# The first branch's gate products, with their weights, ahead of the projections of the differential attention

## The chip, the cores and the metric

The kernel runs on one NeuronCore of one Trainium2 chip. The metric is the device time of one execution in microseconds. Before the change it is 3617.7 us, the median of three runs (3614.82 to 3622.82).

## What is computed

Two batches of token rows (256 and 512 rows, 768 in all) go through two layers with the same weights. A layer has a token mixer and a feed-forward part. This is the mixer, cut to what matters here:

```python
xn = rms_norm(x, norm1_g)
proj = xn @ w_in          # 1024 -> 3*3*384 (A) + 3*512 + 16 (B) + 3*512 (C) + 3*1024 (gates)
# A: dilated window attention on normed, rotated q and k;   o_a (384 wide)
# B: bidirectional mLSTM on conv(b_c), with gates b_g;       o_b (512 wide)
# C: differential attention on normed, rotated q and k;     o_c (512 wide)
gates = sigmoid(gate_pre)                     # three gates of 1024 columns
mixed = gates[0] * (o_a @ w_a) + gates[1] * (o_b @ w_b) + gates[2] * (o_c @ w_c)
x = x + mixed @ w_out
hg, hu = split(rms_norm(x, norm2_g) @ w_ffn_in, 2)
return x + (silu(hg) * hu) @ w_ffn_out
```

## The kernel before

Every matrix product with a weight is made of three TensorE products (high by high, high by low, low by high), because weights and activations are split in two float32r parts. A weight chunk comes in sub-chunks of 512 KB: SyncE loads one into `wraw` (3 slots), ScalarE copies it into `wh` (L1000), VectorE subtracts into `wl` (L1259).

The mixer is one list of steps, `STEPS`, made ahead of time by `schedule()`. Every engine walks the whole list in its order and does its own part of each step, so the list is the order of TensorE, VectorE, ScalarE and GpSimd alike. Two lists are merged in it:

- The dense steps, in a fixed order. A `piece` is one chunk of 384 or 512 columns for one tile of 128 tokens: 24 matmuls. A `gate` step is 128 gate columns for half of the tokens (384): 24 matmuls too. `turn` steps transpose a branch's output for its product with `w_branch`; `branch` steps are those products.
- The side steps: the attention of A (`a_*`), then its merge (`a_merge`), then the mLSTM of B (`b_rows`, `b_gates`, four `b_scan`, `b_columns`, and for each of 8 units `b_conv`, `b_qk`, `b_decay`, `b_score`, `b_out`), then C (`c_fold`, and 24 rounds of `c_score`, `c_turn`, `c_out`). The units 0 to 3 of B have two tiles, the units 4 to 7 four; the rounds of C have two tiles, then four.

The planner takes the next side step when the dense work since the last one, by its own cost table (`dense_cost`: 5.2 for a piece of 512 columns, 3.9 for a gate step), reaches the side step's gap, and when the step named by `side_needs` is past. A dense step writes one of three PSUM banks in turn, and TensorE waits until the step three before has been read.

What the dense steps cost beside TensorE differs. A piece of C's q or k (chunks 13 and 14 before) is a "head" step: ScalarE squares it into a stage slot (L1044), VectorE sums (L1288), ScalarE makes the reciprocal root (L1004, L1005), VectorE scales, multiplies by the gain and rotates (L1294 to L1306). A piece of C's v is one ScalarE copy (L1051). A gate step is three ScalarE passes (L1009 to L1011) and no VectorE work. GpSimd stores every stage slot to DRAM (L768).

Before the change a layer's dense order is: A's nine chunks, B's conv columns, B's gate columns, B's v and o chunks (11, 12), C's q, k, v chunks (13, 14, 15), the 48 gate steps, the branch products. The side steps from A's merge to B's `b_columns` stand between the pieces 12 3 and 14 5; the first `b_qk` (L1811) follows piece 15 0. `b_columns` is 24 small transposes on TensorE (L1797) which wait for the fourth `b_scan` (L1452).

Of the kernel before, what the change touches and what calls it, by code (L numbers as in the profile page):

```python
# [25 lines left out]
P = 128  # L26
D = 1024
KD = D // P
DEPTH = 2
SEQS = ((0, 2), (2, 4))  # L30
NT = 6
# [23 lines left out]
COL_GATE = COL_C + 3 * C_W  # L55
# [9 lines left out]
def chunk_list():  # L65

    chunks = []
    for g in range(A_G):
        for part in range(3):
            col = part * A_G * A_W + g * A_W  # L70
            chunks.append(("a", [("in", 2 * j, 2, col, A_W) for j in range(4)]))
    chunks.append(("bc", [("in", 0, 8, COL_B + h * P, P) for h in range(B_H)]))
    chunks.append(("bg", [("in", 0, 8, COL_BG, 16)]))
    for i in (1, 2):
        chunks.append(("bvo", [("in", 2 * j, 2, COL_B + i * B_W, B_W) for j in range(4)]))
    for i in range(3):
        chunks.append(("c", [("in", 2 * j, 2, COL_C + i * C_W, C_W) for j in range(4)]))
    for i in range(6):
        chunks.append(("gate", [("in", 0, 8, COL_GATE + (4 * i + j) * P, P) for j in range(4)]))
    for b, parts in ((0, ((0, 1), (2, 3))), (1, (range(4),)), (2, (range(4),))):  # L80
        for part in parts:
            chunks.append(("branch", [("branch", *MIX_ROWS[b], 2 * j * P, 2 * P) for j in part]))
    for h in range(2):
        chunks.append(("out", [("wout", 2 * j, 2, h * 512, 512) for j in range(4)]))
    return chunks
# [1 line left out]

CHUNKS = chunk_list()
FIRST_SUB = [sum(len(s) for _, s in CHUNKS[:c]) for c in range(len(CHUNKS) + 1)]
C_BC, C_BG, C_BVO, C_C, C_GATE, C_BRANCH, C_OUT = 9, 10, 11, 13, 16, 22, 26  # L90
FFN_SUB0 = FIRST_SUB[-1]
WOUT = [(0, 0), (1, 0), (0, 1), (1, 1), (2, 0), (2, 1), (3, 0), (3, 1), (4, 0), (5, 0), (4, 1), (5, 1)]

# [1 line left out]
def chunk_of(s):  # L95

    kind = s[0]
    if kind == "piece":
        return s[1], None
    if kind == "bc":  # L100
        return C_BC, s[1]
    if kind == "bg":
        return C_BG, 0
    if kind == "gate":
        return C_GATE + (8 * s[1] + s[2]) // 4, s[2] % 4
    if kind == "branch":
        b, j = s[1], s[2] // 2
        return (C_BRANCH + j // 2, j % 2) if b == 0 else (C_BRANCH + 1 + b, j)
    if kind == "wout":
        return C_OUT + s[2], None  # L110
    return None, None
# [155 lines left out]
def side_needs(s):  # L267

    kind = s[0]
    if kind == "a_load":  # L270
        return ("piece", 3 * PREPS[s[1]][0] + 3, 1) if PREPS[s[1]][0] < 2 else ("bc", 1, 1)
    if kind == "b_rows":
        return ("piece", C_C, 0)
    if kind == "c_lambda":
        return ("gate", 0, 0, 1)
    return None


def schedule():
    steps = [("rms", 0), ("first", 0), ("first", 1), ("rms", 1), ("first", 2), ("first", 3), ("norm", 0), ("rms", 2),  # L280
             ("first", 4), ("first", 5), ("norm", 1), ("rms", 3), ("first", 6), ("first", 7)]
    for t in range(4):
        steps += [("piece", 0, t), ("norm", t + 2)] + ([("rms", t + 4)] if t < 2 else []) + [("piece", 1, t)]
    steps += [("piece", 0, 4), ("piece", 0, 5), ("piece", 1, 4), ("piece", 1, 5)]
    dense = [("piece", 2, t) for t in range(NT)] + [("piece", c, t) for c in range(3, 9) for t in range(NT)]
    dense += [("bc", h, q) for h in range(B_H) for q in range(2)] + [("bg", q) for q in range(2)]
    dense += [("piece", c, t) for c in range(C_BVO, C_GATE) for t in range(NT)]
    dense += [("gate", b, d, q) for b in range(3) for d in range(KD) for q in range(2)]
    for d in range(KD):
        dense += [("branch", 0, d, q) for q in range(2)]  # L290
        if d < NT:
            dense.append(("turn", 1, d))
        if d + 2 < NT:
            dense.append(("turn_load", 1, d + 2))
    dense += [("branch", 1, d, q) for d in range(KD) for q in range(2)]
    dense += [("branch", 2, d, q) for q in range(2) for d in range(KD)]
    side, gone, since = side_order(), set(), 0
    late = [("turn_load", 2, 0), ("turn_load", 2, 1)]
    for t in range(NT):
        late += [("turn", 2, t)] + ([("turn_load", 2, t + 2)] if t + 2 < NT else [])  # L300
    loaded_at = {}
    while dense or side or late:
        if late:
            kind, _, t = late[0]
            free = ("turn", 1, NT - 1) in gone and ("c_norm", t) in gone
            if kind == "turn":
                free = free and ("branch", 0, KD - 1, 1) in gone and (
                    len(steps) >= loaded_at[t] + 4 or not side and not dense)
                free = free or (not side and dense[0] == ("branch", 2, 0, 0))
            if free:  # L310
                if kind == "turn_load":
                    loaded_at[t] = len(steps)
                steps.append(late.pop(0))
                gone.add(steps[-1])
                continue
        ready = bool(side) and (side_needs(side[0][0]) is None or side_needs(side[0][0]) in gone)
        d = dense[0] if dense else None
        blocked = d is None or (d[0] == "branch" and ("turn", d[1], NT - 1) not in gone) or (
            d[0] == "turn" and ("b_out", len(B_UNITS) - 1) not in gone)
        if ready and (blocked or since + ROUND * dense_cost(d) * (side[0][1] > 0) >= side[0][1]):  # L320
            step, gap = side.pop(0)
            if gap:
                since = 0
        else:
            assert not blocked, side[0]
            step = dense.pop(0)
            since += dense_cost(step)
        steps.append(step)
        gone.add(step)
    done = 0  # L330
    for i, (t, h) in enumerate(WOUT):
        steps.append(("wout", t, h))
        if (t, h) == (5, 0):
            steps.append(("ffn_split",))
        if done < NT and i >= WOUT.index((done, 1)):
            steps.append(("rms", NT + done))
            if done:
                steps.append(("norm", NT + done - 1))
            done += 1
    steps += [("rms", NT + t) for t in range(done, NT)] + [("norm", 2 * NT - 1)]  # L340
    return steps
# [11 lines left out]
STAGE = {s: m for m, s in enumerate(STAGED)}  # L353
# [41 lines left out]
def build(nc, io):  # L395
    ctx = ExitStack()
    with ctx:
# [240 lines left out]
        with nc.Fori(0, DEPTH) as layer:  # L638
            with nc.Block() as block:
# [95 lines left out]
                def _(pool):  # L735
# [183 lines left out]
                    for step in STEPS:  # L919
# [20 lines left out]
                        elif kind == "b_columns":  # L940
# [3 lines left out]
                            pool.dma_start(b_w[:, 1, :, :], io["b_wk"][layer].rearrange("h d e -> d h e")  # L944
                                           ).then_inc(b_win, 16)
                            pool.dma_start(b_hg, io["b_hn_g"][layer].partition_broadcast(P)).then_inc(b_win, 16)
                            wait_stage(STAGE["piece", C_C - 1, NT - 1])
                            load_conv(0)
                            load_vo(0)
                        elif kind == "b_conv" and step[1] + 1 < len(B_UNITS):  # L950
                            load_conv(step[1] + 1)
                        elif kind == "b_out":
                            u = step[1]
                            s, h = B_UNITS[u]
                            t0, n = SEQS[s]
                            pool.wait_ge(b_fin, u + 1)
                            pool.dma_start(o_tok[0, t0 * P:(t0 + n) * P, h * P:(h + 1) * P].rearrange(
                                "(t p) e -> p t e", p=P), b_o[:, 0:n, :]).then_inc(b_store, 16)
                            if u + 1 < len(B_UNITS):
                                load_vo(u + 1)  # L960
                        elif kind == "c_lambda":
                            wait_stage(STAGE["piece", C_GATE - 1, NT - 1])
                            load_c(0)
                        elif kind == "c_fold":
                            p = step[1]
                            if p + 1 < NT and C_PREPS[p + 1][0] == C_PREPS[p][0]:
                                load_c(p + 1)
                        elif kind == "c_norm":
                            p = step[1]
                            s, t = C_PREPS[p]  # L970
                            r0 = (SEQS[s][0] + t) * P
                            pool.wait_ge(co_n, p + 1)
                            pool.dma_start(o_tok[1, r0:r0 + P, :], c_o).then_inc(c_store, 16)
                            if p == SEQS[0][1] - 1:
                                load_c(p + 1)
                        elif kind == "turn_load":
                            load_turn(*step[1:])
# [1005 lines left out]
```

## Time and profile before

| | us |
|---|---|
| median of 3 runs | 3617.7 |
| the profiled execution, its own time | 3621.54 |
| its span in the profile | 3619.9 |
| TensorE busy (matmuls) | 3258.0 (90%) |
| VectorE busy | 1596.1 (44%) |
| ScalarE busy | 1164.2 (32%) |
| GpSimd busy | 483.8 (13%) |

The profile holds one execution. Its two layers are alike: `b_columns` stands at 597.3 us and at 2399.2 us. Names in the rows: PE is the matmul side of TensorE, DVE is VectorE, ACT is ScalarE, POOL is GpSimd; L1797 is line 1797 of the kernel; a name in square brackets is what ended the idle time before the instruction.

### The profile page before, as it was taken

What the parts mean: (1) busy time and instruction counts of PE and PEld (TensorE: products, weight loads), DVE (VectorE), ACT (ScalarE), POOL (GpSimd) and SP (SyncE); (2) the same over time, 40 slices, a digit from 0 to 9 for tenths busy, and PEclk for the clock granted to TensorE, in tenths of its full rate; (3) what the DMA queues carried; (4) which work ended last, traced back from release to release, by engine and by line L of the source; (5) the groups of instructions that cost most, each with busy time, mean ns of one, the idle gap of its engine ahead of it and who ended that gap; (6) DMA issues with size and microseconds to landing.
All of it is one profiled execution on the core that took longest, in us unless ns stands there. A gap on an engine that the chain in (4) does not pass through costs nothing. (4 is left out here: it accounts for less than half of the span.)

```text
span 3619.9 us, 45917 instructions
## 1 busy us (share of the span) xinstructions
PE 3258.0 (90%) x17716; PEld 2952.0 (82%) x17716; DVE 1596.1 (44%) x3321; ACT 1164.2 (32%) x2456; POOL 483.8 (13%) x854
## 2 busy tenths in 40 slices
PE   6899988998876999999978899879988779999998
PEld 6789876887766799999878898768877668999997
DVE  5345256453345334434453442564434453344434
ACT  4334423554422221111143334235553222121111
POOL 0111311211233000000001114112112220000000
PEclk9899998999997999999988999999999979999999
DMA  3434433333455122112043344333335551222111
GB/s 128 132 98 132 129 126 98 112 91 99 145 141 162 47 70 70 54 50 70 30 131 96 104 132 126 125 101 105 94 100 156 131 169 35 66 70 70 54 50 64
DMA packets 273050, 358.60 MB, mean 99 GB/s; under 512 B 27128, under 2 KB 209592, under 8 KB 272856
## 3 DMA queue, kind: packets, MB, share of 16 engines
q1 hardware_dynamic: 214520, 182.59, 17.0%
q0 software_dynamic: 58336, 173.45, 15.5%
q8 instruction: 118, 1.93, 0.2%
q14 instruction: 76, 0.62, 0.1%
HBM read 261.27 MB, written 94.69 MB: 98 GB/s over the span
## 5 line engine op out<-in xcount | busy, mean ns | idle before, releaser
L1648 PE MATMUL ps<-wh,xh 128*128 128x384 f32 (+1 forms) x1536 | 579.3, 377 | 19.3 <-DVE wl L1259 6.6
L1649 PE MATMUL ps<-wl,xh 128*128 128x384 f32 (+1 forms) x1536 | 563.8, 367 | 0.0
L1650 PE MATMUL ps<-wh,xl 128*128 128x384 f32 (+1 forms) x1536 | 563.7, 367 | 0.0
L1259 DVE TENSOR_TENSOR wl<-wraw,wh 128x1024 fp32r<-128x1024 f32 (+2 forms) x210 | 232.3, 1111 | 429.0 <-ACT wh L1000 429.0
L1648 PE MATMUL ps<-xh,wh 128*128 128x384 f32 (+1 forms) x1056 | 374.0, 354 | 38.2 <-DVE ol L1345 14.9
L1718 PE MATMUL ps<-xh,wh 128*128 128x384 f32 x1408 | 361.1, 337 | 20.1 <-DVE arena L1635 15.3
L1649 PE MATMUL ps<-xl,wh 128*128 128x384 f32 (+1 forms) x1056 | 360.3, 341 | 0.0
L1650 PE MATMUL ps<-xh,wl 128*128 128x384 f32 (+1 forms) x1056 | 360.2, 341 | 0.0
L1718 PE MATMUL ps<-xl,wh 128*128 128x384 f32 x1408 | 359.0, 336 | 0.0
L1718 PE MATMUL ps<-xh,wl 128*128 128x384 f32 x1408 | 358.8, 335 | 0.0
L1648 PEld LDWEIGHTS ps<-wh,xh 128*128 128x128 f32 x1536 | 299.0, 195 | 55.1 <-DVE ol L1345 7.1
L1650 PEld LDWEIGHTS ps<-wh,xl 128*128 128x128 f32 x1536 | 297.3, 194 | 28.2
L1649 PEld LDWEIGHTS ps<-wl,xh 128*128 128x128 f32 x1536 | 298.7, 194 | 25.8
L1608 DVE SCALAR_TENSOR_TENSOR arena<-arena,ps 128x768 f32<-128x768 f32 x44 | 42.0, 954 | 600.5 <-ACT arena L1221 600.5
L1718 PEld LDWEIGHTS ps<-xh,wh 128*128 128x128 f32 x1408 | 254.0, 189 | 28.4 <-issue 20.4
L1718 PEld LDWEIGHTS ps<-xh,wl 128*128 128x128 f32 x1408 | 255.3, 189 | 0.0
L1718 PEld LDWEIGHTS ps<-xl,wh 128*128 128x128 f32 x1408 | 255.3, 189 | 0.0
L1648 PEld LDWEIGHTS ps<-xh,wh 128*128 128x128 f32 (+1 forms) x1056 | 200.5, 190 | 57.0 <-DVE ol L1345 15.6
L1221 ACT ACTIVATE arena<-ps 128x768 f32<-128x768 f32 x44 | 35.8, 813 | 614.4 <-PE ps L1718 614.4
L768 POOL DMA_DIRECT2D qkv_a<-stage x108 | 59.2, 548 | 1231.8 <-DVE stage L1306 1093.5
L1000 ACT ACTIVATE wh<-wraw 128x1024 fp32r<-128x1024 f32 (+2 forms) x210 | 199.9, 959 | 40.1 <-DMA wraw<-in_w_in 28.9
L1650 PE MATMUL ps<-wh,ol 128*128 128x512 f32 x528 | 206.0, 390 | 0.0
(211 smaller groups left out, 5315.8 us busy)
## 6 DMA issues: line engine op xcount, KB each, us to landing
wraw<-in_w_in SPq DMA_DIRECT2D x96, 512.0 KB, 4.1
wraw<-in_w_ffn_in SPq DMA_DIRECT2D x88, 512.0 KB, 4.0
wraw<-in_w_in SPq DMA_DIRECT2D x72, 384.0 KB, 3.4
wraw<-in_w_ffn_out SPq DMA_DIRECT2D x44, 512.0 KB, 3.4
qkv_a<-stage POOLq DMA_DIRECT2D x108, 192.0 KB, 2.2
gate_t<-stage POOLq DMA_DIRECT2D x96, 192.0 KB, 2.2
stage<-gate_t POOLq DMA_DIRECT2D x96, 192.0 KB, 2.8
mix_t<-stage POOLq DMA_DIRECT2D x64, 192.0 KB, 3.8
```

Source lines behind the costliest of these rows:

```text
L768: pool.dma_start(dst, src).then_inc(stored[m % SLOTS], 16)
L1000: act.activation(wh[:, half, j, 0:w], wraw[:, n % RAW, 0:w], ACT.Copy).then_inc(w_hi, 1)
L1221: act.activation(f_e[:, ft, :].rearrange("p (h n) -> p h n", h=2), ps[:, 4 * ft:4 * ft + 2, 0:HALF_TOK], ACT.Tanh, scale=0.5).then_inc(f_e ...
L1259: dve.tensor_tensor(wl[:, half, j, 0:w], wraw[:, n % RAW, 0:w], wh[:, half, j, 0:w].bitcast(F32), ALU.subtract).then_inc(w_lo, 1)
L1608: fch.link(dve.scalar_tensor_tensor(e2, e2, 1.0, ps[:, 4 * ft:4 * ft + 2, 0:HALF_TOK], ALU.add, ALU.mult))
L1648: pe.matmul(out, ah, bh, start=first, stop=False)
L1649: pe.matmul(out, ah, bl, start=False, stop=False)
L1650: return pe.matmul(out, al, bh, start=False, stop=last)
L1718: mm = pe.matmul(pair[0:cols, q, 0:HALF_TOK], w[:, half, j, sl_], v[:, k, q * HALF_TOK:(q + 1) * HALF_TOK], start=(k == 0 and w is wh and ...
```

## The change

The six gate chunks (two for each branch) were after C's three chunks. The two of the first branch's gate now stand ahead of them, in the list of weight chunks and in the dense order. So the chunk numbers of C become 15, 16, 17, and those of the gates (13, 14, 18, 19, 20, 21). Three places follow: `b_rows` needs only B's gate columns, `c_lambda` needs C's last piece, and the two waits of GpSimd name the chunks by their new numbers. No instruction is added or removed.

```diff
     for i in (1, 2):
         chunks.append(("bvo", [("in", 2 * j, 2, COL_B + i * B_W, B_W) for j in range(4)]))
+    gates = [("gate", [("in", 0, 8, COL_GATE + (4 * i + j) * P, P) for j in range(4)]) for i in range(6)]
+    chunks += gates[0:2]
     for i in range(3):
         chunks.append(("c", [("in", 2 * j, 2, COL_C + i * C_W, C_W) for j in range(4)]))
-    for i in range(6):
-        chunks.append(("gate", [("in", 0, 8, COL_GATE + (4 * i + j) * P, P) for j in range(4)]))
+    chunks += gates[2:6]
...
-C_BC, C_BG, C_BVO, C_C, C_GATE, C_BRANCH, C_OUT = 9, 10, 11, 13, 16, 22, 26
+C_BC, C_BG, C_BVO, C_C, C_BRANCH, C_OUT = 9, 10, 11, 15, 22, 26
+C_GATE = (13, 14, 18, 19, 20, 21)
...
-        return C_GATE + (8 * s[1] + s[2]) // 4, s[2] % 4
+        return C_GATE[(8 * s[1] + s[2]) // 4], s[2] % 4
...
     if kind == "b_rows":
-        return ("piece", C_C, 0)
+        return ("bg", 1)
     if kind == "c_lambda":
-        return ("gate", 0, 0, 1)
+        return ("piece", C_C + 2, NT - 1)
...
-    dense += [("piece", c, t) for c in range(C_BVO, C_GATE) for t in range(NT)]
-    dense += [("gate", b, d, q) for b in range(3) for d in range(KD) for q in range(2)]
+    dense += [("piece", c, t) for c in range(C_BVO, C_BVO + 2) for t in range(NT)]
+    dense += [("gate", 0, d, q) for d in range(KD) for q in range(2)]
+    dense += [("piece", c, t) for c in range(C_C, C_C + 3) for t in range(NT)]
+    dense += [("gate", b, d, q) for b in (1, 2) for d in range(KD) for q in range(2)]
...
-                            wait_stage(STAGE["piece", C_C - 1, NT - 1])
+                            wait_stage(STAGE["piece", C_BVO + 1, NT - 1])
...
-                            wait_stage(STAGE["piece", C_GATE - 1, NT - 1])
+                            wait_stage(STAGE["piece", C_C + 2, NT - 1])
```

## Rows read from the trace of the kernel before

**Rows 1.** The page's first part: busy time, share, instructions of each engine.

```profile
PE 3258.0 (90%) x17716; PEld 2952.0 (82%) x17716; DVE 1596.1 (44%) x3321; ACT 1164.2 (32%) x2456; POOL 483.8 (13%) x854
```

**Rows 2.** TensorE's waits, 510 to 614 us: total, times, longest.

```profile
PE ps L1797 <- DVE arena L1452: 16.3, 1, 16.3
PE ps L1648 <- DVE ol L1345: 3.1, 2, 2.7
```

**Rows 3.** Stretches: length, PE, PEld, DVE, ACT, POOL busy, PEclk, DMA share, GB/s.

```profile
532.00:540.00 8.00, 7.70 (x23) 6.13 (x24) 6.70 (x20) 1.59 (x5) 0.00 (x0) 0.64 0.31 98
614.00:700.00 86.00, 86.00 (x440) 74.82 (x438) 42.50 (x115) 49.46 (x113) 19.19 (x32) 1.00 0.38 114
```

**Rows 4.** Timeline of TensorE: start, duration, what, idle before in brackets.

```profile
510.21 0.49 PE L1700 MATMUL ps<-ident,arena 128*128 128x128 f32 x3
...
516.01 0.49 PE L1700 MATMUL ps<-ident,arena 128*128 128x128 f32 x3
...
597.32 2.72 PE L1797 MATMUL ps<-ident,arena 4*128 4x4 f32 x24 [16.26 <-DVE arena L1452]
...
613.76 1.03 PE L1811 MATMUL ps<-arena 128*128 128x256 f32 x4
...
634.50 1.03 PE L1811 MATMUL ps<-arena 128*128 128x256 f32 x4
...
677.24 0.45 PE L1648 MATMUL ps<-xh,wh 128*128 128x384 f32 x1
...
685.67 0.59 PE L1832 MATMUL ps<-arena 128*128 128x256 f32 x2
```

**Rows 5.** Timeline of VectorE: a head, a weight split and a scan.

```profile
573.29 0.67 DVE L1288 TENSOR_REDUCE head_s<-stage 128x8 f32<-128x512 f32 x1
...
576.83 1.22 DVE L1259 TENSOR_TENSOR wl<-wraw,wh 128x1024 fp32r<-128x1024 f32 x1
577.97 1.21 DVE L1448 TENSOR_TENSOR_SCAN arena<-arena 4x512 f32<-4x512 f32 x1
...
582.22 0.67 DVE L1288 TENSOR_REDUCE head_s<-stage 128x8 f32<-128x512 f32 x1
```

**Rows 6.** Timeline of VectorE: the start of `b_gates`.

```profile
556.84 2.07 DVE L1426 TENSOR_SCALAR arena<-arena,gate_bias 4x768 f32<-4x768 f32 x4
```

**Rows 7.** Timeline of ScalarE: `b_gates`, a unit's last decay, a gate step, a weight split.

```profile
560.72 1.49 ACT L1109 ACTIVATE arena<-arena 4x1536 f32<-4x1536 f32 x1 [6.71 <-DVE arena L1429]
...
620.00 0.35 ACT L1148 ACTIVATE arena<-ps,arena 128x128 f32<-128x128 f32 x1
...
654.22 0.49 ACT L1009 ACTIVATE stage<-ps 128x384 f32<-128x384 f32 x1 [0.75 <-PE ps L1650]
...
655.73 1.04 ACT L1000 ACTIVATE wh<-wraw 128x1024 fp32r<-128x1024 f32 x1
```

**Rows 8.** Timeline of VectorE: one two-tile unit (decay, conv, score, out).

```profile
617.65 0.88 DVE L1484 TENSOR_TENSOR arena<-ps,masks 128x128 f32<-128x128 f32 x4
...
621.59 0.43 DVE L1475 TENSOR_TENSOR arena<-arena 128x256 f32<-128x256 f32 x1 [1.52 <-ACT arena L1011]
...
624.33 0.42 DVE L1495 TENSOR_TENSOR arena<-ps,arena 128x256 f32<-128x256 f32 x1
...
629.24 0.16 DVE L1509 COPY unit_s<-ps 128x4 f32<-128x4 f32 x1 [3.76 <-PE ps L1847]
...
633.69 0.43 DVE L1529 TENSOR_TENSOR arena<-arena 128x256 f32<-128x256 f32 x1
```

**Rows 9.** Timeline of TensorE: rounds of C beside and after the branch products.

```profile
1061.73 1.13 PE L1870 MATMUL ps<-arena 64*128 64x512 f32 x4
...
1064.09 0.42 PE L1648 MATMUL ps<-xh,wh 128*128 128x384 f32 x1
...
1098.38 2.08 PE L1870 MATMUL ps<-arena 64*128 64x512 f32 x4 [3.60 <-ACT arena L1176]
...
1107.09 2.08 PE L1870 MATMUL ps<-arena 64*128 64x512 f32 x4 [3.89 <-ACT arena L1176]
```

## The prediction

> **What bounds the kernel now.** I read the page first. TensorE is busy for 90% of the span, twice VectorE [rows 1], and no instruction is added or removed. So the change can only move TensorE's idle time. The view of TensorE's waits over the stretch from A's merge to the first `b_qk` shows one wait that towers over the rest: 16.3 us ahead of `b_columns`, for the fourth scan on VectorE, with 3.1 us of bank waits before it [rows 2]. The stretch after it, where the mLSTM units stand beside C's v pieces and the first gate steps, has TensorE busy for all of its 86 us at a granted clock of 1.00 [rows 3]. So one stretch is held up by VectorE and the next one has room, on VectorE above all (42.5 us of 86 [rows 3]). The change swaps what stands beside them: the heads of C (much VectorE work) leave the first stretch and enter the second.
>
> The timelines then give the sizes. A piece of 512 columns takes TensorE 5.5 us (two turns are 5.80 apart, a turn being 0.25); two gate steps take 8.43, one 4.2; one two-tile unit, `b_qk` to `b_qk`, takes 20.74 with three pieces, so its own TensorE work is 20.74 - 16.5 = 4.2 [rows 4]. On VectorE a head is 3.5 us from its reduction to the split after it (573.29 to 576.83), a weight split 1.1, a scan over 512 tokens 4.25 (577.97 to 582.22) and one over 256, by length, 2.5 [rows 5]. On ScalarE a gate step is 1.5 us (654.22 to 655.73) and a split 1.0 [rows 7].
>
> **The first stretch** (per layer; times are those of the first one). Before, from `turn` 0 1 at 510.21 to the first `b_qk` at 613.76 there are 103.55 us [rows 4], with 13 pieces: 71.5. So 32.0 us are not dense work: turns, columns, and idle.
>
> After, worked out from the code for both orders: two gate steps follow each turn, the turns keep their places against the merges. A pair with its turn is 8.7, so `turn` 0 5 falls at 510.4 + 4 x 8.7 = 545.2. VectorE has only a merge and a split in such a pair, and no head, so the 3.1 us of bank waits [rows 2] go. Then come eight gate steps, 33.6 us: TensorE is at `b_columns` at 578.9. Where is the fourth scan? `b_gates` on VectorE follows the split of gate step 0 4 0 (TensorE 549.6, ScalarE 1.5 + 1.0, VectorE 1.1: 553.3). It takes 2.07 and an operation of about 1.8, up to ScalarE at 560.72 - 556.84 = 3.9 [rows 6, 7]: 557.2. ScalarE then has two passes of 1.49 [rows 7]: 560.2. In list order follow gate step 0 5 0 and its split (560.2 + 1.5 + 1.0 + 1.1 = 563.8), a subtraction of about 1.7 and scan 0 (568.1). The split of 0 6 0 has to wait for TensorE (566.3 + 1.5 + 1.0 + 1.1 = 569.9), then scans 1 and 2 (576.7), the split of 0 7 0 (ScalarE 577.3, VectorE 578.4), scan 3: 582.7. TensorE waits about 4 us instead of 16.3. From `b_columns` to the first `b_qk` stand two pieces, as before, and the same loads on GpSimd (they wait for `b_columns` itself), so I take the same 613.76 - 597.32 = 16.4 [rows 4]: `b_qk` 0 at 582.7 + 16.4 = 599.1. That is 88.9 us for 16 gate steps and 2 pieces (78.2), so 10.7 not dense. **Gain 32.0 - 10.7 = 21.3 us.** Bounds: 23 if the wait at `b_columns` is under 2.5, 17 if GpSimd's loads for `b_gates` come 4 us late.
>
> **The second stretch.** After, `b_qk` 0 to `b_qk` 4 hold 12 pieces of C, of which nine are heads. The list puts three in each unit: one ahead of `b_score`, one with a split ahead of `b_out`, one with a split ahead of the next `b_qk`. VectorE's cycle, from one `b_decay`:
>
> - decay, conv and its wait for ScalarE: 4.4 (617.65 to 621.59 and 0.43 [rows 8]); the square of the next head hides but 0.1; head 3.5; score 1.1 (624.33 to about 625.5 [rows 8]): at 9.2
> - meanwhile ScalarE's last decay ends 620.35 - 617.65 = 2.7 after the start [rows 7, 8], TensorE scores (0.7) and does its piece (5.5): at 8.9, squared at 9.5. VectorE waits 0.3 for it
> - head 3.5, split 1.1, `b_out` 4.9 (629.24 to 634.12 [rows 8]), head 3.5, split 1.1: at 23.6 to 24.0
>
> TensorE's own need is 3 x 5.5 + 4.2 = 20.7. Every engine walks one list, so TensorE waits for VectorE at each `b_score` (the decays), 2.8 us by this layout, and a little at `b_out` and `b_qk`. Behind TensorE's wait stands the next head's piece, on which VectorE waits in turn. So what TensorE loses there comes back in VectorE's cycle.
>
> Whether it loses more than the wait is the disputed cost. An idle time of 2.7 us [rows 2] stands ahead of a stretch of 8 us at a granted clock of 0.64 [rows 3], between the levels of 2.4 and 1.2 GHz, in which a piece took 8.25 instead of 5.7. So a short wait can cost up to 2.5 us again. From below: nothing, cycle 24.0. From above: 2 us in each cycle, 26. I take 25, as the first idle times that fall in a cycle are of the size of the one seen. Sum: the first unit's decay is late, since the two heads ahead of it wait for `b_conv` 0 (loads), starting at about 606.9; three cycles of 25; then conv of a four-tile unit, head, score, TensorE's out and one piece, about 17: `b_qk` 4 at 699. Need: 12 x 5.5 + 4 x 4.2 = 82.8. **Loss 699 - 599.1 - 82.8 = 17 us** (14 without clock loss, 20 with 2 us a cycle), where before there is none [rows 3]. If VectorE's room were enough, it would be 2.7.
>
> The Trainium skill (TensorE: Matmul & The Clock Gate, "HAM oscillation — how this bites in real kernels") says that a kernel pays the clock's fall again at every idle gap between its bursts of matmuls, not once. By that rule this change, which makes some seven gaps of 3 us out of one of 16, costs the 20 of the upper bound; by the waits alone it costs 14. The row of 0.64 speaks for the rule, and the sum above takes the middle.
>
> **The four-tile units.** Two of them have one piece between decay and score (5.5) where they had two gate steps (8.4). TensorE comes 2.9 earlier, which it needs only if ScalarE's decays are done. 0 to 2 x 2.9 a layer; I take **2.5**.
>
> **The rounds of C.** The planner counts 3.9 for a gate step and 5.2 for a piece; the shifted order leaves each round of C one dense step later. Where rounds 22 and 23 stood behind the last product of branch 1 (with 21 after it), now 21 does too. A round beside branch products takes TensorE 1064.09 - 1061.73 = 2.4; behind them, one chain of TensorE, VectorE and ScalarE, it takes 1107.09 - 1098.38 = 8.7 [rows 9]. **Loss 6.3**; bounds 4 (the mixing on VectorE has run dry sooner) to 8.
>
> Moved without cost: the weight loads on SyncE and their splits, same count and spacing; the stores on GpSimd (gate steps need fewer waits than heads); C's loads, still behind the last unit of B.
>
> **Sum** per layer: -21.3 + 17 + 2.5 + 6.3 = +4.5; two layers +9. The profiled execution (3621.5) would be 3630.5; the median is 3.8 below it, so 3617.7 + 9 = 3626.7, say 3627. What a measurement can tell from no change is 0.2%, 7.2 us.
>
> **Rivals.**
>
> - *VectorE has room (faster).* In the units' stretch it is busy for half of the time [rows 3], and nine heads and six splits add 38 us to about 100. If heads fit between the units' waits, the second loss is 2.7 or so: -21.3 + 4 + 2.5 + 6.3 = -8.5 a layer, 3601. It decides if VectorE's cycle is under 20.7; I add 24, so the rows speak against it. The Trainium skill (Perfetto Trace Analysis, "Optimization Strategy") says that interleaving stretches with different busiest engines may pay; that is this rival. Chance 0.18.
> - *No clock loss, equal sums.* Cycle 24.0, loss 14: +1.5 a layer, 3621. TensorE would have to keep its clock through waits of 2.8 us. Chance 0.27.
> - *The forecast*: cycle of 25 to 26, +4 to +7.5 a layer, 3625 to 3633. Chance 0.40.
> - *The scan wait stays (slower by more).* Scan 3 stands behind splits which wait for gate steps on ScalarE; if `b_gates` comes late (its four loads are behind GpSimd's stores), TensorE still waits 10 or more: 6 us less gain, +10.5 a layer, 3639. Chance 0.11.
> - *It does nothing*: the first stretch's idle time does not shrink, since it is the scan chain alone. Then +20 a layer, 3658. Against it: three heads and the waits of 7 us between scans go. Chance 0.04.
>
> **How the numbers follow.** The likeliest is 3627, its own range 3622 to 3634. Leaving out the last rival, half of the one before, and the far end of the first: 3603 to 3642. Faster by over 0.2% (under 3610.5): the first rival and a little of the second, 0.20. Slower by over 0.2% (above 3624.9): the last two and three quarters of the forecast, and a part of the second's spread, 0.50. Between: 0.30.
>
> **What would show it.** `b_columns` waits about 4 us, not 16, at about 583; no bank waits between the turns; the first `b_qk` near 599; waits of 2 to 3 us at `b_score` (L1832) of the units 0 to 3 on VectorE or on ScalarE behind it; two-tile units 24 to 26 apart instead of 20.7; granted clock under 1.00 there; one more round of C, 8.7 apart, ahead of the last turns. A units' stretch with no waits makes the prediction wrong towards faster; an unchanged wait at `b_columns`, towards slower.

## The result, and the profile after

The changed kernel takes 3605.27 us (median of 6 runs, 3600.2 to 3607.37), beside 3618.22 us of the kernel before on the same chip (6 runs, 3612.48 to 3622.82). The ratio is 0.9963, its 95% interval 0.995 to 0.9976: 9 to 18 us faster, a gain. The forecast was 3627, slower. The profiled execution took 3606.51 us with a span of 3604.9, 15.0 under the span before.

The page after, its first part, answers to [rows 1]:

```profile
PE 3249.8 (90%) x17716; PEld 2945.5 (82%) x17716; DVE 1598.8 (44%) x3321; ACT 1165.6 (32%) x2456; POOL 483.3 (13%) x854
```

The instructions are the same, and yet TensorE is busy for 8.2 us less; the other 6.8 of the 15.0 us are idle time. With the same matmuls, fewer busy us mean a higher granted clock: its mean over the span is 0.960 where it was 0.952. The prediction said that only idle time can move, though its own sum counts clock losses. TensorE's timeline of the first layer after, at the places of [rows 4]:

```profile
511.58 0.49 PE L1704 MATMUL ps<-ident,arena 128*128 128x128 f32 x3
...
584.01 2.72 PE L1801 MATMUL ps<-ident,arena 4*128 4x4 f32 x24 [4.04 <-DVE arena L1456]
...
599.52 1.02 PE L1815 MATMUL ps<-arena 128*128 128x256 f32 x4
...
625.71 1.10 PE L1815 MATMUL ps<-arena 128*128 128x256 f32 x4 [0.78 <-DVE arena L1523]
...
650.02 1.10 PE L1815 MATMUL ps<-arena 128*128 128x256 f32 x4 [0.74 <-DVE arena L1523]
...
674.30 1.10 PE L1815 MATMUL ps<-arena 128*128 128x256 f32 x4 [0.71 <-DVE arena L1523]
...
699.00 1.88 PE L1815 MATMUL ps<-arena 128*128 128x512 f32 x4
```

The wait at `b_columns` is 4.04 us instead of 16.26 [rows 4]. The first `b_qk` stands at 599.52 (forecast 599.1) and `b_qk` 4 at 699.00 (forecast 699). The units are 26.2, 24.3, 24.3 and 24.7 apart. Their waits, from 599 to 700 us, where the kernel before had none:

```profile
PE ps L1836 <- ACT arena L1152: 8.0, 4, 2.7
PE ps L1815 <- DVE arena L1523: 2.2, 3, 0.8
PE ps L1851 <- DVE arena L1500: 1.1, 1, 1.1
```

Two of the four waits at `b_score`, those of the units 2 and 3:

```profile
660.16 1.10 PE L1836 MATMUL ps<-arena 128*128 128x256 f32 x4 [2.33 <-ACT arena L1152]
...
684.45 1.10 PE L1836 MATMUL ps<-arena 128*128 128x256 f32 x4 [2.30 <-ACT arena L1152]
```

The stretches after, with the columns of [rows 3], first the two-tile units, then the four-tile units:

```profile
600.00:700.00 100.00, 88.68 (x386) 69.41 (x385) 72.91 (x191) 43.19 (x112) 16.84 (x28) 0.97 0.33 102
700.00:808.00 108.00, 106.32 (x539) 84.68 (x538) 54.67 (x125) 61.20 (x133) 16.75 (x27) 1.00 0.32 96
```

and the four-tile units of the kernel before:

```profile
697.00:811.00 114.00, 111.77 (x589) 93.75 (x588) 54.35 (x127) 69.18 (x150) 18.85 (x30) 0.99 0.32 96
```

Inside the two-tile units the clock is low in two places only, from 610.0 us and from 627.8 us. It is at 1.00 after the wait at 660.16:

```profile
610.00:614.50 4.50, 4.50 (x13) 3.62 (x14) 2.69 (x5) 3.11 (x9) 0.40 (x1) 0.62 0.21 64
627.80:631.50 3.70, 3.70 (x10) 2.94 (x10) 2.99 (x7) 2.00 (x5) 2.13 (x3) 0.55 0.24 73
660.00:675.00 15.00, 14.13 (x67) 11.62 (x68) 10.60 (x28) 5.78 (x15) 1.64 (x3) 1.00 0.30 90
```

In the four-tile units, TensorE's only waits before (697 to 811 us) and after (700 to 808 us), and the one place before where the clock is low:

```profile
PE ps L1847 <- DVE arena L1496: 2.2, 2, 1.1
...
PE ps L1836 <- ACT arena L1152: 1.7, 2, 0.8
...
701.20:705.00 3.80, 3.80 (x14) 3.80 (x14) 3.01 (x10) 2.83 (x9) 0.35 (x1) 0.55 0.83 245
```

Counted as the prediction counts (time that is not dense work, with 5.5 us for a piece and 4.2 for a gate step), the sum of a layer reads:

| term | forecast | layer 0 | layer 1 |
|---|---|---|---|
| first stretch, `turn` 0 1 to `b_qk` 0 | -21.3 | -22.3 | -21.5 |
| two-tile units, to `b_qk` 4 | +17 | +16.0 | +15.7 |
| four-tile units, to the end of `b_out` 7 | +2.5 | -2.1 | -1.7 |
| from there to branch 2, rounds of C in it | +6.3 | -1.2 | +0.9 |
| sum | +4.5 | -9.6 | -6.6 |

The rest of the kernel is 1.2 us longer in all, so -9.6 - 6.6 + 1.2 = -15.0, the difference of the spans. The first two terms came near the forecast. The last two did not: they were forecast 4.4 and 6.4 us a layer too high on average, some 22 of the 24 us by which the forecast of the profiled time (3630.5) missed 3606.5.

The last term has to be explained: there is indeed one more round of C behind branch 1's last product, and yet no time is lost. TensorE before, from that product to the first one of branch 2 (its second and third rounds, 1098.38 and 1107.09, are in [rows 9]):

```profile
1082.60 0.34 PE L1650 MATMUL ps<-xh,wl 128*128 128x384 f32 x1
1089.64 2.08 PE L1870 MATMUL ps<-arena 64*128 64x512 f32 x4 [6.70 <-ACT arena L1176]
...
1112.49 2.04 PE L1892 MATMUL ps<-arena 128*128 128x128 f32 x8 [2.27 <-DVE arena L1567]
...
1134.66 0.66 PE L1648 MATMUL ps<-oh,wh 128*128 128x384 f32 x1 [1.46 <-DVE ol L1345]
```

and after:

```profile
1073.12 0.34 PE L1654 MATMUL ps<-xh,wl 128*128 128x384 f32 x1
1080.08 2.08 PE L1874 MATMUL ps<-arena 64*128 64x512 f32 x4 [6.62 <-ACT arena L1180]
...
1088.89 2.06 PE L1874 MATMUL ps<-arena 64*128 64x512 f32 x4 [3.97 <-ACT arena L1180]
...
1094.04 1.13 PE L1874 MATMUL ps<-arena 64*128 64x512 f32 x4 [0.49 <-ACT arena L1180]
...
1102.76 2.08 PE L1874 MATMUL ps<-arena 64*128 64x512 f32 x4 [5.56 <-ACT arena L1180]
...
1126.46 0.66 PE L1652 MATMUL ps<-oh,wh 128*128 128x384 f32 x1 [1.46 <-DVE ol L1349]
```

That is 51.7 us with three rounds before and 53.0 with four after. The rounds start 8.8, 5.15 and 8.7 us apart. The 5.15 (1088.89 to 1094.04) is a round with nothing else in it; the first 8.8 holds mixing steps, the 8.7 a norm. And VectorE is still mixing when TensorE has finished the products: the last mixing step (L1325) starts at 1094.86 before and at 1085.37 after, 12 us behind the last product. The norm (L1571) comes behind it, at 1100.83 before:

```profile
1094.86 0.56 DVE L1325 TENSOR_TENSOR stage<-ps,stage 128x384 f32<-128x384 f32 x1 [3.00 <-DMA stage<-gate_t]
...
1100.83 0.69 DVE L1571 TENSOR_REDUCE unit_s<-arena 128x4 f32<-128x512 f32 x1 [0.70 <-ACT arena L1189]
```

GpSimd's queue shows what paces the mixing. Before:

```profile
1082.07 0.55 POOL L783 DMA_DIRECT2D stage<-gate_t  x1 [3.25 <-DMA mix_t<-stage]
1083.01 0.86 POOL L804 DMA_DIRECT2D mix_t<-stage  x1 [0.39 <-issue]
1087.64 0.55 POOL L783 DMA_DIRECT2D stage<-gate_t  x1 [3.77 <-DMA mix_t<-stage]
...
1107.97 0.84 POOL L973 DMA_DIRECT2D o_tok<-arena  x1
```

Each mixing step first loads the gate of three steps ahead, into the slot (of four) whose store has only just been issued. So the queue stands still for that store's landing, 3.3 to 3.8 us a step here, and the step's own store waits behind it. Norm 4's store, behind this queue, leaves at 1107.97, 4.4 us after its data were ready (L1577 ends at 1103.5), and VectorE's copy for round 20's `c_out` waits 3.4 us for it; after, it leaves at 1099.49 and VectorE does not wait for it. So the bare round added 5.15 us, and some 3.4 of them came back at this store. This gave the first theory: **the mixing sets this stretch, and rounds of C under it are nearly free.** Its rival: **the round costs what the prediction said, and something else gained as much.**

### The profile page after: what moved, and what is told of

The parts are those of the page before. It is cut to its first block and busy times, and to the rows that moved or that the text cites. A ratio compares the mean times of both kernels' runs of the same rounds, so it can differ in the third digit from the quotient of the medians.

```text
span 3604.9 us, 45917 instructions
## 1 busy us (share of the span) xinstructions
PE 3249.8 (90%) x17716; PEld 2945.5 (82%) x17716; DVE 1598.8 (44%) x3321; ACT 1165.6 (32%) x2456; POOL 483.3 (13%) x854
```

## The experiments

All are timed against the kernel before on the same chip. Edits are given against the kernel before or the changed one, as named.

**1 to 3: the rounds moved alone.** The gap of C's first `c_fold` in `c_order` (14) shifts the folds and rounds of C behind it as well, so these runs price that whole shift, of which the round behind branch 1 is one part:

```diff
-            order += [(("c_fold", p0 + t), GAP_C[0] if t else 14 - 5 * s)]
+            order += [(("c_fold", p0 + t), GAP_C[0] if t else 15 - 5 * s)]
```

Kernel before, gap 15, so that it too has four rounds behind branch 1:

> The kernel before, with the one planner gap ahead of the first fold of C raised from 14 to 15 (10 for the second sequence). The folds 2 to 5 and the rounds 8 to 22 of C then stand one or a few dense steps later, as they do in the changed kernel, and four rounds instead of three stand behind the last product of branch 1; the dense order is untouched. Theory 'price of the prediction' (a round behind the products costs 8.7 and gives 2.4 back): +6.3 a layer, 3618 + 12.6 = about 3631. Theory 'mixing queue' (the 8.7 held two mixing steps of branch 1, which GpSimd's queue paces at some 4.7 us each, and the round went in their shade; a round by itself is 5.15, and C's norm store gets out of that queue): 0 to +2 a layer less about 3, so 3612 to 3621.

Measured: 3621.61 us, ratio 1.0013 (1.0003 to 1.0023), +4.7 us (1 to 8). The price of the prediction was +12.6.

Changed kernel, gap 12, three rounds:

> The changed kernel with the same gap lowered from 14 to 12: the rounds of C one dense step earlier, three of them behind the last product of branch 1 as in the kernel before. Price of the prediction: 12.6 less than the changed kernel, about 3593. Mixing queue: within 4 of the changed kernel, 3601 to 3609.

Measured: 3603.29 us, 0.9968 (0.9956 to 0.998).

Changed kernel, gap 15, five rounds:

> The changed kernel with that gap at 15: five rounds of C behind the last product of branch 1. Price of the prediction: +12.6, 3618. Mixing queue: no mixing step is left to shade the fifth, so it costs a round by itself, 5.15 - 2.4 = 2.8 a layer: 3611.

Measured: 3605.07 us, 0.9967 (0.9955 to 0.9979). Three, four and five rounds cannot be told apart (0.9968, 0.9963, 0.9967); the 3611 that the mixing theory gave for the fifth round is missed too. The price of 12.6 is absent in both kernels; in the kernel before, 1 to 8 us of it remain.

**4 and 5: gate loads two steps ahead.** The same edit in the changed kernel and in the one before takes most of the queue's wait away: the slot that is loaded is then the one stored a whole step earlier.

```diff
-                            for i in range(GSLOTS - 1):
+                            for i in range(GSLOTS - 2):
                                 load_gate(i)
...
-                        if i + GSLOTS - 1 < len(MIXES):
-                            load_gate(i + GSLOTS - 1)
+                        if i + GSLOTS - 2 < len(MIXES):
+                            load_gate(i + GSLOTS - 2)
```

Changed kernel:

> The changed kernel with the gate loads of the mixing issued two steps ahead instead of three (GpSimd's load for step i+2 goes into the slot whose store was issued two steps ago, not one, so the queue waits less for a landing). Mixing queue: the 3.2 us waits of GpSimd for the store of the step before go, VectorE's waits for the gate tile shrink from 43 us a layer, and TensorE's bank waits beside the branch products (about 20 us a layer) with them: 8 to 20 us a layer less, 3565 to 3590. If C's rounds and not the mixing pace this part: within 4 of the changed kernel.

Measured: 3572.06 us, 0.988 (0.9864 to 0.9895). Kernel before:

> The kernel before with the gate loads of the mixing issued two steps ahead instead of three, so that with the changed kernel in that form (3572) the change can be weighed where the mixing queue no longer shades C's rounds. The traces put the change without the rounds at -8 a layer (-22 in the first stretch, +16 in the second, -2 in the four-tile units). Mixing queue theory: the shade is thinner, the moved round costs up to its own price, 5.15 - 2.4 = 2.8 a layer, so the change is worth 10 to 16 here: 3582 to 3588. Price of the prediction (+6.3 a layer whatever paces the rest): 3572 + 16 - 12.6 = about 3575.

Measured: 3571.17 us, 0.9871 (0.9856 to 0.9886). By the ratios the kernels gain 30 and 47 us, so the queue of the mixing is a cost of its own. GpSimd's waits of the kernel before, 950 to 1135 us:

```profile
POOL stage L783 <- DMA mix_t<-stage: 90.3, 30, 5.3
```

and with loads two ahead, 935 to 1106 us:

```profile
POOL stage L783 <- DMA mix_t<-stage: 21.7, 12, 3.7
```

But here my expectation missed: the change was to keep its gain, and it is worth nothing (0.988 against 0.9871, the intervals overlap). The traces show where it went. TensorE of the kernel before with loads two ahead:

```profile
1067.16 0.34 PE L1650 MATMUL ps<-xh,wl 128*128 128x384 f32 x1
1067.43 1.13 PE L1870 MATMUL ps<-arena 64*128 64x512 f32 x4
...
1072.30 1.13 PE L1870 MATMUL ps<-arena 64*128 64x512 f32 x4 [1.82 <-ACT arena L1176]
...
1081.03 2.08 PE L1870 MATMUL ps<-arena 64*128 64x512 f32 x4 [5.56 <-ACT arena L1176]
...
1105.19 0.66 PE L1648 MATMUL ps<-oh,wh 128*128 128x384 f32 x1 [1.46 <-DVE ol L1345]
```

and of the changed kernel with loads two ahead:

```profile
1058.03 0.34 PE L1654 MATMUL ps<-xh,wl 128*128 128x384 f32 x1
1058.30 1.13 PE L1874 MATMUL ps<-arena 64*128 64x512 f32 x4
...
1065.28 1.15 PE L1874 MATMUL ps<-arena 64*128 64x512 f32 x4 [4.37 <-ACT arena L1180]
...
1070.12 1.13 PE L1874 MATMUL ps<-arena 64*128 64x512 f32 x4
...
1078.72 2.08 PE L1874 MATMUL ps<-arena 64*128 64x512 f32 x4 [5.56 <-ACT arena L1180]
...
1102.31 0.66 PE L1652 MATMUL ps<-oh,wh 128*128 128x384 f32 x1 [1.46 <-DVE ol L1349]
```

The stretch is 37.7 us with three rounds and 43.9 with four (38.4 and 45.8 in layer 1). With the queue repaired, the last mixing step of the kernel before starts 1.6 us behind the last product (1068.72) and not 12, and the extra round costs 6.2 us here, 7.4 in layer 1. Counted from the end of `b_out` 7 to branch 2, as in the table above, the term of the rounds is +6.1 and +9.9, where the forecast had +6.3. The first three terms are -7.2 and -8.7 in this pair, so the rounds take all of it back. Runs 9 to 12 test this.

**6: heads beside the four-tile units.** Changed kernel, with the weight chunks and the dense steps in the order: the first branch's gate, v, half of the second's gate, q, k, the rest. The chunks' part:

```diff
-    chunks += gates[0:2]
-    for i in range(3):
-        chunks.append(("c", [("in", 2 * j, 2, COL_C + i * C_W, C_W) for j in range(4)]))
-    chunks += gates[2:6]
+    chunks.append(gates[0])
+    chunks.append(gates[1])
+    chunks.append(("c", [("in", 2 * j, 2, COL_C + 2 * C_W, C_W) for j in range(4)]))
+    chunks.append(gates[2])
+    chunks.append(("c", [("in", 2 * j, 2, COL_C + 0 * C_W, C_W) for j in range(4)]))
+    chunks.append(("c", [("in", 2 * j, 2, COL_C + 1 * C_W, C_W) for j in range(4)]))
+    chunks.append(gates[3])
+    chunks.append(gates[4])
+    chunks.append(gates[5])
...
```

> The changed kernel with another order of the chunks behind the first branch's gate: C's v, the first half of the second gate, C's q, C's k, the rest of the gates. The heads then stand beside the four-tile units, the two-tile units have v pieces and gate steps; C's rounds keep their dense steps exactly. Theory of the second stretch (VectorE's cycle of heads and a two-tile unit is longer than TensorE's): the waits at b_score of units 0 to 3 go, 12 to 15 a layer; beside four-tile units VectorE has 36 us per unit for 15 of its own work and four heads (14), so little comes back, 0 to 3: 3575 to 3585. Rival, that the waits come from the moved order as such (GpSimd's stores and loads of the units behind more stage stores): within 5 of the changed kernel, 3600 to 3610.

Measured: 3620.63 us, 1.0008 (0.9999 to 1.0017), a clear miss. The two-tile units do lose their waits at `b_score` (20.7, 18.8 and 21.8 apart, the last, where the heads begin, 24.6), but the heads only move the trouble. TensorE's largest wait from 600 to 815 us, and the four-tile stretch:

```profile
PE ps L1848 <- ACT arena L1164: 17.0, 4, 4.3
```

```profile
700.00:812.00 112.00, 99.23 (x453) 73.21 (x452) 74.06 (x177) 46.53 (x109) 13.41 (x21) 0.95 0.26 77
```

Each four-tile unit waits 4.3 us for its decays at `b_score`, and the granted clock of the stretch falls from 1.00 to 0.95. From `b_qk` 0 to the end of `b_out` 7 it takes 216.6 us, the changed kernel 208.1: 8.5 more a layer, enough for the 15 us by which this run is slower than the changed kernel.

**7 and 8: lighter heads.** In both kernels C's heads are made without gain and rotation; so they compute something else. What is left of a head is the reduction, the scaling and one short operation:

```diff
+                        if c >= 9:
+                            dve.tensor_scalar(dst[:, :, 0:ROT], dst[:, :, 0:ROT], 1.0, None, ALU.mult).then_inc(h_ready, 1)
+                            return
                         chain.link(dve.tensor_tensor(dst, dst, gain[:, q_k, :].unsqueeze(1).to_broadcast([P, n, HD]),
```

Changed kernel:

> The changed kernel with the gain and the rotation left out for the heads of C (one short operation in place of four and the gain), about 1.45 us of VectorE less for each of the 24 heads. That part of the computation is left out. If VectorE's cycle sets the second stretch: 24.3 - 4.4 = 19.9, below TensorE's 20.7, so 12 to 16 a layer less: 3573 to 3581. If not: 3600 to 3607.

Measured: 3577.43 us, 0.9892 (0.9876 to 0.9907). Kernel before:

> The kernel before with the same part left out. Five heads stand in the chain of the scans and some with the merges: the wait at b_columns falls from 16.3 to about 9, the bank waits ahead of it go (3, and some clock): 9 to 13 a layer less, 3591 to 3599. If the wait at b_columns is the scan chain alone: 3612 to 3618.

Measured: 3594.41 us, 0.9939 (0.9926 to 0.9953). TensorE's waits from 480 to 800 us at `b_columns` and `b_score`, in the changed kernel:

```profile
PE ps L1804 <- DVE arena L1459: 4.0, 1, 4.0
PE ps L1839 <- ACT arena L1152: 3.9, 5, 0.8
```

and in the kernel before:

```profile
PE ps L1800 <- DVE arena L1455: 11.4, 1, 11.4
```

In the changed kernel the two-tile units are 20.7, 21.7, 21.7 and 21.7 apart and their stretch takes 85.8 us instead of 99.5. In the kernel before the first stretch takes 91.4 us instead of 103.6. So VectorE's work in the heads sets the waits of the two-tile units, and a good part of the first stretch before; a wait of 11.4 us stays at `b_columns` there, with the lighter heads still in it.

What the clock adds can be read from the changed kernel. Its two-tile stretch is 99.5 - 82.8 = 16.7 us over the need. 11.3 of them are waits (8.0 + 2.2 + 1.1). The two places of low clock account for 3.4: 4.5 us at 0.62 and 3.7 at 0.55. The other 2.0 are not traced.

**9 to 12: the number of rounds, with loads two ahead.** Both edits above together, at other gaps. Changed kernel, gap 12, three rounds:

> Changed kernel, loads two ahead as in the run before at 3572.1 us, and the rounds of C one gap earlier, so that 3 of them stand behind branch 1's products instead of 4. In the traces with loads two ahead the stretch from the last product of branch 1 to the first of branch 2 took 43.9 us with 4 rounds and 37.7 with 3, 6.2 a layer: price theory (the round costs its full price once mixing no longer sets this stretch) 5.6 to 12.4 faster than 3572, so 3560 to 3566. Rival (the gain of the change is lost elsewhere, the rounds are still covered): 3569 to 3575.

Measured: 3559.58 us, 0.983 (0.9814 to 0.9847), 12.5 under the same kernel with four rounds (18 by the ratios). Gap 10, two rounds:

> The same with 2 rounds behind branch 1's products (two gaps earlier). Price theory: 11 to 25 faster than 3572, so 3547 to 3561, less what the rounds then cost ahead of branch 1's end, which could give back half. Rival (rounds covered): 3569 to 3578.

Measured: 3563.86 us, 0.9845 (0.9831 to 0.9858). Neither range held it. Kernel before, gap 12, two rounds:

> Kernel before with loads two ahead (3571.2) and its rounds one gap earlier: 2 behind branch 1 instead of 3. Price theory: 5.6 to 12.4 faster, 3559 to 3566. Rival (rounds covered): 3569 to 3573. Against the changed kernel with 3 rounds it should stay within 4 us, as at the gap of 14.

Measured: 3573.28 us, 0.9874 (0.9859 to 0.9889): no gain, where the price gave 3559 to 3566 and its rival 3569 to 3573; and 14 us from the changed kernel with three rounds, where 4 were expected. Gap 15, four rounds:

> Kernel before with loads two ahead and 4 rounds behind branch 1, as many as the changed kernel has at 3572.1. Price theory: 5.6 to 12.4 slower than 3571.2, 3577 to 3584, so that at an equal number of rounds the change is worth 5 to 12 us. Rival (rounds covered): 3571 to 3574, and the change is worth nothing at an equal number either.

Measured: 3590.28 us, 0.992 (0.9906 to 0.9933), 19 us slower than with three and above the 3577 to 3584 that were expected.

The stretch from branch 1's last product to branch 2's first one, layer 0 / layer 1, read from TensorE's timeline of all these runs:

| rounds behind branch 1 | 2 | 3 | 4 | 5 |
|---|---|---|---|---|
| before, loads three ahead | | 51.7 / 52.4 | 54.0 / 53.9 | |
| after, loads three ahead | | 50.8 / 52.0 | 53.0 / 51.8 | 52.9 / 52.0 |
| before, loads two ahead | 31.3 / 33.1 | 37.7 / 38.4 | 43.7 / 42.6 | |
| after, loads two ahead | 32.8 / 33.9 | 38.4 / 39.5 | 43.9 / 45.8 | |

With loads three ahead a round more costs -0.2 to 2.3 us here, with loads two ahead 4.2 to 6.4, near the 5.15 of the bare round. That decides between the theories for this stretch. It also settles the miss of runs 4 and 5: at an equal number of rounds and with loads two ahead the changed kernel is faster by 0.003 with two rounds (0.9845 against 0.9874) and by 0.004 with three (0.983 against 0.9871) and with four (0.988 against 0.992), the last two some 15 us, near the 8 us a layer that its first three terms give. As the change is made, it adds a round, and the round takes the 15 us back.

From three rounds to two the stretch shrinks by another 5 to 6 us, but the one ahead of it, from `b_out` 7 to branch 1's last product, grows by 3.6 to 7.7 (changed kernel 257.0 to 264.7, kernel before 261.0 to 264.6 in layer 0). Over both stretches, with loads two ahead, the fourth round costs 5.1 to 9.6 us a layer, but the third only -2.1 to 2.8; with loads three ahead the fourth costs -1.4 to 5.5. So the price holds for the fourth round and not for the third. The gap moves the earlier rounds too, and no run moves one round alone; what sets the stretch ahead stays open.

The lowest median is that of run 9: the change, the loads two ahead and the rounds one gap earlier, 3559.58 us.

## Why the prediction was wrong

- **What bounds the kernel: right.** No instruction changed, the wait at `b_columns` and the room in the units' stretch were the two sides of the change. Not only idle time moved, though: 8.2 of the 15.0 us are busy time.
- **The first stretch, -21.3: right** (-22.3 and -21.5). The scans stand behind splits and gate steps as laid out; the wait is 4.0 us, the bank waits are gone. [Rows 2] leave out two more of them, 1.5 and 0.7 us, so TensorE's waits from 510 us to `b_qk` 0 fell from 21.5 to 4.0. Run 8 shows the heads' part: with lighter ones this stretch was 12 us shorter.
- **The two-tile units, +17: right in the sum** (+16.0 and +15.7) **and in the wait, not in the clock's share.** The cycle of VectorE sets the pace, and TensorE waits 2.7, 0.7, 2.3 and 2.3 us at the four `b_score`. Ten heads stand there, not nine; the time was added up with ten. VectorE's decays start at 607.1, 633.0, 657.3 and 681.6 us: a cycle of 25.9 and two of 24.3, where the forecast had 25 for each and 24.0 without clock loss. The slow matmuls from 610.0 us made the next head late (VectorE waits 2.6 us for its square, 1.0 in the next cycle) and cost the first cycle its 1.6. Those from 627.8 us cost the second cycle nothing, for TensorE then waited 0.7 us at `b_score` instead of 2.3. So slow matmuls ahead of a wait are paid out of the wait. The Trainium skill (TensorE: Matmul & The Clock Gate, "HAM oscillation — how this bites in real kernels") has the clock's fall paid anew at each gap of a loop, in a kernel whose gaps are longer than these. This trace does not bear that out for every gap: of eight waits between 599.5 and 699 us, one of 2.71 has a slow stretch right behind it and one of 0.78 has one 2.1 us behind it, and two of 2.3 us have none. In layer 1 there are three slow stretches.
- **The four-tile units, +2.5: mis-sized, with the wrong sign;** they gave 2.1 and 1.7 back. The loss was put on ScalarE's decays coming too late for TensorE. That wait is there, but small: two of 0.84 us at `b_score`. The kernel before had two of 1.12 us at `b_out` and one stretch of 3.8 us at a granted clock of 0.55, some 1.7 us lost, and both are gone; the clock is 1.00. The lower bound of nothing took the stretch before for free of loss, which it was not.
- **The rounds of C, +6.3: this is the step that failed,** with -1.2 and +0.9 in its place. The move was foreseen rightly (one more round behind branch 1). Its price came from [rows 9] as 8.7 - 2.4. But the two rounds that are 8.7 apart there have a norm between them, which does not come with the added round; the bare round is 5.15. And the 52 us in which they stand were not set by the rounds alone. The mixing on GpSimd's queue is 12 us behind at that place and holds the norm's store back, and a round fits largely into its waits. With that queue repaired (runs 4, 5, 9 to 12) a round costs 4.2 to 6.4 us in that stretch, and the fourth one 12 to 19 us a kernel; the third cost the kernel nothing that can be measured. The bound of "4, the mixing has run dry sooner" had the dependence the wrong way round: the mixing does not run dry, it is late itself.
- **The rivals.** "VectorE has room" named the nearest time, 3601, by a mechanism that the waits at `b_score` refute. "No clock loss" is right for two of the three cycles (24.3 beside its 24.0) and wrong for the first. The scan's wait did not stay. The true case, that the added round is free because something else is later, was missing from the list.

## What to carry to other kernels

Two steps that are 8.7 us apart in a stretch need not cost 8.7 each: ask first what else stands between them and what sets the stretch, and price a moved step by what would then end last. Here a load issued ahead reached the slot whose store had just been issued and held up the whole queue behind it; one step less of lead gave 0.8 and 1.3%, more than the change itself. And a gain measured beside such a queue may hold only beside it: with the queue repaired the same change was worth nothing, until the round that it had pushed back was moved forward again.

## What the runs showed that was not expected

- One step less of prefetch is faster by some 30 us in the changed kernel and 47 in the one before.
- Waits of 4.3 us, one for each four-tile unit, bring the granted clock of the stretch to 0.95 (run 6), where waits of 0.84 us left it at 1.00 (after).
- The granted clock also fell where TensorE had not waited: in the kernel before it was busy without a gap from 600 us on, and from 701.2 to 705 us the clock was 0.55.
